# A two-layer hybrid decoder step on eight cores: a new order of all engines in a mixer step, earlier feed-forward loads, and some norms finished in the next layer

### What is the reference?

```python
proj = x @ w_in                                     # [q | f | i | g | B | C | h], 512 columns each
log_f = logaddexp(log(lb), log1p(-lb) + log_sigmoid(f)); k = 1 - exp(log_f)
# per head, S is 128 x 128:  S_t = diag(f_t) S_{t-1} + k_t (x) i_t ;  o_t = S_t^T silu(q_t)
o = o * rsqrt(mean(o * o) + 1e-6) * onorm_g * silu(g)
yc = B * conv3(C * h)                               # causal depthwise convolution of width 3
x = layer_norm(alpha * x + concat(o, yc) @ w_out)
x = layer_norm(alpha * x + square(relu(x @ w_ff1)) @ w_ff2)
```

### What does the change do?

**PE, mixer step.** `values(0)` moves between the forget and the query products, `values(1)` between the two query products. The first state product moves up to the place between the third and the fourth convolution products. In the sample step the products with the sample's states begin later.

**ScalarE, mixer step.** The copy of the second state (`state_copy(l, s, 1)`) leaves the end of the step and comes in the next step behind the first forget; the values are copied ahead of the queries; queries come ahead of keys. **VectorE:** the older block's `add_state(1)` goes behind the first forget; queries go ahead of the older block's outputs; `add_state(0)` goes from the end of the step to the third channel of the convolution. **POOL:** the first query's exponent goes ahead of the second keys; in the sample step the last four states are loaded behind an affine.

**Feed-forward.** The first weight pair is issued in the last mixer step. The sample states go with items 3 to 18. SyncE loads the first two of them right behind the transposes. In layer 1 the sample tile is the last unit. In the last group, the norm of a unit's last tile goes into the next unit's `gate`, behind two of its squared tiles. The affines of tiles 12 to 15 of layer 0 move from the end of that layer to step 0 of layer 1 on POOL. At the end, VectorE applies the affine of tiles 13, 15 and 16. The first weight loads of the kernel come in the order `f`, `values`, `q`.

```diff
-ITEMS = [(gi, u) for gi in range(len(GROUPS)) for u in range(len(UNITS))]
-END = 15
+ITEMS = [[(gi, u) for gi in range(len(GROUPS)) for u in order] for order in ((0, 1, 2, 3, 4), (0, 1, 2, 4, 3))]
+NITEM = len(ITEMS[0])
+ENDS = [15, NPT]
+SG0 = 3
...
             old("o", 1)
+            e.wait_ge(*d_win[2].at(l))
+            values(l, k, s, 0)
             e.wait_ge(*d_win[0].at(l))
             q(0)
             old("ms", 0)
             if s != SAMPLE:
+                values(l, k, s, 1)
                 q(1)
             old("ms", 1)
-            e.wait_ge(*d_win[2].at(l))
-            values(l, k, s, 0)
-            if s != SAMPLE:
-                values(l, k, s, 1)
-            else:
-                sample_outputs(l, k, 0, 4)
...
             gate_c_h(l, k, s, 2)
+            if s != SAMPLE:
+                state_product(l, s, 0)
             gate_c_h(l, k, s, 3)
...
             else:
-                state_product(l, s, 0)
                 g(0)
...
-                if 1 <= it <= 16:
-                    group_product(l, it - 1)
+                if SG0 <= it < SG0 + 16:
+                    group_product(l, it - SG0)
...
             forget(l, k, s, 0)
+            if p1:
+                state_copy(l, prv, 1)
             if p0:
                 square(l, k, prv, 0)
             if both:
                 forget(l, k, s, 1)
             if p1:
                 square(l, k, prv, 1)
+            values(l, k, s, 0)
+            queries(l, s, 0)
             keys(l, k, s, 0)
-            queries(l, s, 0)
             if p0:
                 root(l, k, prv, 0)
+            query_scale(l, s, 0)
             if both:
+                queries(l, s, 1)
                 keys(l, k, s, 1)
-                queries(l, s, 1)
-            query_scale(l, s, 0)
+                values(l, k, s, 1)
...
                 output_gate(l, s, 1)
-                state_copy(l, s, 1)
...
+                    if late is not None and ci == 0 and fc == 1:
+                        norm(l, 1, late)
...
+            forget(l, k, s, 0)
             if p1:
                 add_state(l, prv, 1)
-            forget(l, k, s, 0)
             if both:
                 forget(l, k, s, 1)
+            queries(l, k, s, 0)
             if p0:
                 output(l, prv, 0)
-            queries(l, k, s, 0)
+            if both:
+                queries(l, k, s, 1)
             if p1:
                 output(l, prv, 1)
-            if both:
-                queries(l, k, s, 1)
...
             conv_taps(l, k, s, 2)
+            if both:
+                add_state(l, s, 0)
+            conv_u(l, k, s, 3)
             conv_mix(l, k, s, 2)
-            conv_u(l, k, s, 3)
...
-            if both:
-                add_state(l, s, 0)
             output_gate(l, k, s, 0)
...
+            query_exponent(l, s, 0)
             if both:
                 keys(l, k, s, 1)
-            query_exponent(l, s, 0)
...
                 query_exponent(l, s, 1)
+            if k == NSTEP - 1:
+
+                e.wait_ge(*p_q.at(l, s, 1))
+                load_f1(l, 0)
+                load_f2(l, 0)
...
+            if l and k == 0:
+
+                affine(0, 1, 12)
+                affine(0, 1, 13)
...
+            if l and k == 0:
+                affine(0, 1, 14)
+                affine(0, 1, 15)
...
-            e.wait_ge(*p_q.at(l, LAST, 1))
-            load_f1(l, 0)
-            load_f2(l, 0)
             affine(l, 0, 2 * prv)
...
+            for g in range(2):
+                e.dma_start(out=S0f[g], in_=sh[l, g]).then_inc(*d_s0[g].next(l, g))
             e.wait_ge(*g_st.at(l, LAST, "end", 1))
             e.dma_start(out=hp[l], in_=A).then_inc(*d_hp.next(l))
```

More of the change, by code:

```diff
@@ L867, in scalar_program @@
             root(l, k, prv, 1)
+            late = None
             gate(l, 0)
@@ L870, in scalar_program @@
             norm(l, 0, 2 * prv + 1)
-            for it, (gi, u) in enumerate(ITEMS):
-                if it + 1 < len(ITEMS):
-                    gate(l, it + 1)
+            for it, (gi, u) in enumerate(ITEMS[l]):
+                if it + 1 < NITEM:
+                    gate(l, it + 1, late)
+                    late = None
                 if gi == len(GROUPS) - 1:
                     tile0, ntl = UNITS[u]
-                    for i in range(tile0, tile0 + ntl):
+                    for i in range(tile0, tile0 + ntl - 1):
                         norm(l, 1, i)
+                    late = tile0 + ntl - 1
+                    if it + 2 >= NITEM:
+                        norm(l, 1, late)
+                        late = None
     def vector_program(e):
@@ L1082, in gather @@
         def gather(l, it):
-            gi, u = ITEMS[it]
+            gi, u = ITEMS[l][it]
             tile0, ntl = UNITS[u]
-            end = l == DEPTH - 1 and it == len(ITEMS) - 1
+            end = l == DEPTH - 1 and gi == len(GROUPS) - 1
             for i in range(tile0, tile0 + ntl):
@@ L1101, in gather @@
                         centre(l, 1, i - 1)
-                        if end and i % 2 == 0:
+                        if end and i - 1 == 13:
                             affine(l, 1, i - 1)
@@ L1105, in gather @@
                 centre(l, 1, tile0 + ntl - 1)
-                if end:
+                if end and tile0 + ntl - 1 in (15, NPT):
                     affine(l, 1, tile0 + ntl - 1)
@@ L1129, in vector_program @@
             mask_keys(l, 0)
-            for it in range(len(ITEMS)):
-                if 1 <= it <= 16:
-                    group_sum(l, it - 1)
-                    if it < 16:
-                        mask_keys(l, it)
+            for it in range(NITEM):
+                if SG0 <= it < SG0 + 16:
+                    group_sum(l, it - SG0)
+                    if it - SG0 < 15:
+                        mask_keys(l, it - SG0 + 1)
                 gather(l, it)
@@ L1243, in step @@
                 load_states(l, k + 1, 4, 6)
+            if l and k == 0:
+                affine(0, 1, 12)
+                affine(0, 1, 13)
             if p0:
                 affine(l, 0, 2 * prv)
+            if not both:
+                load_states(l, k, 12, 16)
             if both:
@@ L1257, in gpsimd_program @@
         load_x(0, ORDER[0][0])
-        load_win(0, 1)
-        load_win(0, 0)
+        for b in (1, 2, 0):
+            load_win(0, b)
         e.memset(ones_s, 1.0 / 128.0)
@@ L1267, in gpsimd_program @@
         made(e.memset(RMS.rearrange("p (a b) -> p a b", b=8)[:, :, 0:1], 0.0), "all")
-        for b in (2, 5, 6):
+        for b in (5, 6):
             load_win(0, b)
@@ L1389, in sync_program @@
             e.dma_start(out=LNB, in_=ln_b[1][l:l + 1, :].to_broadcast([128, D])).then_inc(*d_ln.next(l, 1))
-            for g in range(16):
-                if g >= 2:
-                    e.wait_ge(*g_s0.at(l, g - 2))
-                    e.dma_start(out=hs[l, g - 2], in_=S0f[g % 2]).then_inc(*d_sn[g % 2].next(l, g - 2))
-                    e.wait_ge(*d_sn[g % 2].at(l, g - 2))
+            for g in range(2, 16):
+                e.wait_ge(*g_s0.at(l, g - 2))
+                e.dma_start(out=hs[l, g - 2], in_=S0f[g % 2]).then_inc(*d_sn[g % 2].next(l, g - 2))
+                e.wait_ge(*d_sn[g % 2].at(l, g - 2))
                 e.dma_start(out=S0f[g % 2], in_=sh[l, g]).then_inc(*d_s0[g % 2].next(l, g))
@@ L1403, in sync_program @@
                     turn(l, 1, ORDER[l + 1][k], XTc[k], d_xc[k].next(l + 1, ORDER[l + 1][k]))
-        for tile0, ntl in UNITS:
+        for u in (0, 1, 2, 4, 3):
+            tile0, ntl = UNITS[u]
             for i in range(tile0, tile0 + ntl):
-                if tile0 == 12 and i in (13, 15):
+                if i in (13, 15, NPT):
                     e.wait_ge(*v_ln.at(DEPTH - 1, 1, i, "aff"))
```

39 lines of the change are left out of this document (20 added, 19 removed).

### Where does the old version spend its time?

The page is one execution under the profiler, slowest core; times in us unless marked ns, Lnnn a source line. Parts: engine busy times, 40 slices in busy tenths (PEclk is TensorE's granted clock), DMA queues, the critical chain, the costliest instruction groups (busy, mean ns, idle before and its releaser), DMA issues.

```text
span 1931.6 us, 27923 instructions; the slowest of 8 cores (1908.2 to 1931.6 us)
## 1 busy us (share of the span) xinstructions
PE 1654.1 (86%) x10212; PEld 951.4 (49%) x10212; DVE 894.6 (46%) x1411; ACT 756.0 (39%) x1697; POOL 655.7 (34%) x490
## 2 busy tenths in 40 slices
PE   3887898868499999999969868888368999999995
PEld 2665666543244444444546546666133444444442
DVE  1565677653242222216756655666234422121466
ACT  2443454533134233233246556555222333434222
POOL 3256455542010000007844653445321100100175
PEclk8998999979799999999989899999688999999998
DMA  9723212145733005035620331111755330130022
GB/s 150 170 44 54 69 39 52 48 91 89 164 93 72 28 27 93 6 56 108 123 58 14 46 48 18 23 23 34 114 98 137 82 71 23 42 79 1 12 88 87
DMA packets 96610, 129.23 MB, mean 67 GB/s; under 512 B 57696, under 2 KB 62176, under 8 KB 96480
## 3 DMA queue, kind: packets, MB, share of 16 engines
q0 software_dynamic: 26816, 74.46, 22.7%
q1 hardware_dynamic: 69664, 52.99, 10.0%
HBM read 143.81 MB, written 31.33 MB: 91 GB/s over the span
## 4 chain that ended last, share of the span: by engine, by line
PE 57%; POOL 14%; DVE 13%; DMA 6%; issue 5%; ACT 3%; SPq 1%; POOLq 0%; DVEq 0%; ACTq 0%
PE ps L584 22%; PE ps L612 21%; PE ps L346 8%; PE ps L490 4%; POOL arena L1172 4%; POOL arena L1170 3%; DVE arena L976 2%; DMA arena<-w_in 2%; DMA arena<-w_ff 2%; POOL arena L1191 1%; DVE arena L974 1%; DMA xb<-arena 1%; DVE arena L890 1%; POOL arena L1180 1%; POOL arena L1196 1%
## 5 line engine op out<-in xcount | busy, mean ns | idle before, releaser
L584 PE MATMUL ps<-arena 128*128 128x512 bf16 (+1 forms) x2560 | 485.9, 351 | 51.5 <-DMA arena<-w_ff 44.2
L612 PE MATMUL ps<-arena 128*128 128x512 bf16 x2176 | 485.1, 383 | 52.3 <-DVE arena L1079 52.3
L346 PE MATMUL ps<-arena 128*128 128x256 bf16 (+1 forms) x3456 | 414.1, 282 | 107.9 <-DVE arena L947 70.4
L346 PEld LDWEIGHTS ps<-arena 128*128 128x128 bf16 x3456 | 337.0, 104 | 163.2 <-issue 116.3
L847 ACT ACTIVATE ps<-ps 128x512 f32<-128x512 f32 (+1 forms) x320 | 166.5, 520 | 573.7 <-PE ps L584 573.6
L584 PEld LDWEIGHTS ps<-arena 128*128 128x128 bf16 x2560 | 232.9, 99 | 299.7 <-issue 58.9
L612 PEld LDWEIGHTS ps<-arena 128*128 128x128 bf16 x2176 | 213.1, 99 | 306.6 <-issue 63.0
L1096 DVE TENSOR_TENSOR arena<-ps,arena 128x512 f32<-128x512 f32 x272 | 185.6, 688 | 290.0 <-PE ps L612 290.0
L1170 POOL TENSOR_TENSOR arena<-arena 128x1024 f32<-128x1024 f32 x66 | 161.2, 2443 | 412.7 <-DVE arena L890 412.4
L1311 POOL TENSOR_TENSOR arena<-arena 128x512 f32<-128x512 f32 x32 | 34.5, 1079 | 450.6 <-DVE arena L1079 450.6
L1079 DVE TENSOR_TENSOR arena<-ps,arena 128x512 f32<-128x512 f32 x32 | 22.1, 692 | 331.3 <-PE ps L594 262.7
(11 more groups left out here) (115 smaller groups left out, 1586.8 us busy)
## 6 DMA issues: line engine op xcount, KB each, us to landing
arena<-w_ff POOLq DMA_DIRECT2D x32, 1024.0 KB, 14.5
arena<-w_in POOLq DMA_DIRECT2D x14, 1024.0 KB, 18.3
xb<-arena POOLq DMA_DIRECT2D x51, 256.0 KB, 3.0
arena<-xp SPq DMA_DIRECT2D x8, 1024.0 KB, 7.8
arena<-sh SPq DMA_DIRECT2D x32, 256.0 KB, 2.7
hs<-arena SPq DMA_DIRECT2D x32, 256.0 KB, 2.0
yp<-arena SPq DMA_DIRECT2D x16, 512.0 KB, 2.6
arena<-xpt POOLq DMA_DIRECT2D x8, 512.0 KB, 8.3
```

What stands on the lines that cost most here:

```text
L346: ins = e.matmul(ps_out, lhsT=w[:, dk, cols], rhs=xt[:, dk, 0:n], start=dk == 0, stop=dk == 7)
L584: ins = e.matmul(psum[b][:, 0:n], lhsT=F1[c % 4][:, dk, fc * 128:(fc + 1) * 128], rhs=xt, start=dk == 0, stop=dk == 7)
L612: ins = e.matmul(psum[b][:, 0:512], lhsT=HID[it % 2][:, ci * 4 + fk, j * 128:(j + 1) * 128], rhs=F2[c % 4][:, fk, half * 512:(half + 1) * ...
```

### How long did it take before?

| | |
|---|---|
| time, median of 3 runs (lowest, highest) | 1932.79 us (1929.82, 1940.65) |
| profiled execution: its time, the span of its slowest core | 1933.18 us, 1931.6 us |
| spans of the eight cores | 1908.2 to 1931.6 us |
| PE busy, PEld busy | 86%, 49% |
| DVE, ACT, POOL busy | 46%, 39%, 34% |

### What was predicted before the run?

TensorE, busy 86% of the span, was taken as the bound, so only its waits could be won. From 1933.2 us the terms -75.3 (feed-forward starts), -2, -8, 0 and +3.4 gave 1851, range 1816 to 1884.

### What happened to the run time?

Faster: a run takes 3.2% less time than it did.

The changed kernel takes 1871.72 us (median of 4 runs, 1868.53 to 1881.04) against 1935.94 of the kernel before in the runs beside it: ratio 0.968 with a 95% interval of 0.963 to 0.973, 64 us less. The forecast was 1851, its range 1816 to 1884.

What follows compares the result with a forecast made beforehand.

Steps and rivals of the forecast that it cites:

- feed-forward start, layer 0: Start of layer 0's feed-forward: weight and state-sum waits of 45.9 us go, a token wait of 7.8 comes; net 38.1 gained.
- feed-forward start, layer 1: Start of layer 1's feed-forward: waits of 50.6 us go, a token wait of 13.4 comes; net 37.2 gained.
- late norm: Feed-forward one-tile item: two products squared ahead of the norm shorten PE's 7.4 us of waits; 2 us gained, both layers.
- start of layer 1: First keys of layer 1 start sooner with four affines moved behind the exponents, less meetings with convolution taps; 8 us gained.
- mixer steps: Reordered mixer steps: earlier forget scan and clock gains against a late add; taken as 0, bounds -31 to +18 us.
- the end: Behind PE's last product: the single tile's sums, statistics and affine come last on VectorE; 3.4 us lost, bounds -2 and +5.
- F: Start of the first forget scan on VectorE in a mixer step; forecast to move 1.5 us forward.
- the mixer pays: Rival: in mixer steps the add behind the forget costs more than the earlier scan gains; +25 us, 1876, chance 0.20.
- The mixer wins: Rival: the wait for the outputs stays short or costs no clock, each step falls to 42.9 us; 1820, chance 0.18.
- Slower than before: Rival: outputs, values, queries and ScalarE all wait on the add, from 5.9 us per step on; 1949 at 7, chance 0.04.
- The moved loads help: Denies the rival that PE still waits 44.2 us for feed-forward weights because POOL's issue is late; about 1895, chance 0.04.
- not as late as in the old trace: Denies the rival that PE stands for the last token transposes as long as in the old trace; 1895 us, chance 0.06.

Runs made afterwards that it cites:

- loads_behind: Changed kernel with tile 15's affine and store ahead of the second weight pair, and second and third pairs waiting for the last transpose; 1842.0 us, ratio 0.949.
- store_first: Changed kernel with the affine and store of tile 15 ahead of the second weight pair's loads on GpSimd; 1885.5 us, ratio 0.972.
- sample_fourth: add_first and loads_behind together, with the sample tile fourth of five units in layer 1 too, its affine back on GpSimd; 1767.3 us, ratio 0.913.
- affines_back: sample_fourth with the affines of tiles 12 to 15 of layer 0 at that layer's end again; 1774.1 us, ratio 0.917.
- add_first: Changed kernel with the copy and add of the older block's second state ahead of the first forget; 1798.1 us, ratio 0.927.
- first_load_back: sample_fourth with the first feed-forward weight pair issued at the end of the mixer again; 1803.5 us, ratio 0.932.

### Why was the prediction right and wrong?

| term (us) | predicted | measured, median of the cores |
|---|---|---|
| feed-forward start, layer 0 | -38.1 | -38.0: 18.1 and 27.5 went, 7.6 came |
| feed-forward start, layer 1 | -37.2 | -27.1: 16.5 and 26.1 went, 15.5 came |
| late norm | -2 | -1.8: 7.4 to 5.6 on the slowest cores |
| start of layer 1 | -8 | -6.2; with the old step -8.9; undone on the best version 8.0 |
| mixer steps | 0 | +19.1 (to some 3), of which 14 with the new step's order |
| the end | +3.4 | +1.6 |

**The feed-forward starts** went by the mechanism that was given, in layer 0 with its size too. There every link holds: the store was issued 16.5 us behind the end of the projection (437.23 + 6.9) and landed 13.95 later, the transpose took 15.04, and PE stood 9.45 on this core and 7.6 in the median, against 7.8 forecast. loads_behind and store_first show the cause that was given: the loads ahead of the store, not its own length. One bound did not hold: a store of its usual 3.0 was to bring the gain to 93.5, but in store_first it took 3.1 and the transpose behind it 32.7, and the kernel lost 14 us. The loads had to wait for the transpose too.

In layer 1 the term was 10 us too large. 8 of these are in two rows that I took for the kernel's. The wait of 26.4 for `w_ff` in the earlier trace rows is core 2's alone; on the other seven cores the trace before has 14.8 to 17.6. PE's timelines of core 2 and, for the highest of the seven, core 4:

```profile
1393.97 9.79 PE L584 MATMUL ps<-arena 128*128 128x512 bf16 x32 [26.40 <-DMA arena<-w_ff]
1390.56 8.59 PE L584 MATMUL ps<-arena 128*128 128x512 bf16 x32 [17.55 <-DMA arena<-w_ff]
```

Against the median this is 9.9 too much, of which core 2's shorter wait for the sum (24.2, median 26.1) takes 1.9 back. The other 2 are in the tokens, which came 45.1 us behind the projection, as in layer 0 (45.6), not the 41.0 that I took from the old layer 1.

**The start of layer 1** was right in size. The taps beside the affines did pay. VectorE in step 0 of layer 1:

```profile
948.91 2.62 DVE L986 SCALAR_TENSOR_TENSOR arena<-arena 128x256 f32<-128x256 f32 x1 [0.64 <-ACT arena L755]
...
966.71 2.47 DVE L988 SCALAR_TENSOR_TENSOR arena<-arena 128x256 f32<-128x256 f32 x1
```

Five of the eight taps took 2.05 to 2.62 us instead of 0.48. That agrees with the rule that the Trainium skill states (SBUF — State Buffer, Who interferes with whom): the pair of ports that VectorE shares with GpSimd is an exclusive lock. The sum that the prediction drew from it, a gain of only -1 to 5, is not what came: 6.2 us are gained, and 8 to 9 with the step's own order undone or repaired. On sample_fourth the same five taps pay (2.06 to 2.61 us); in affines_back seven of the eight take 0.48 to 0.49 and one 1.15, and still its layer 1 starts 8.0 us later. So most of what the five taps paid fell into slack, as the forecast of 8 had it.

**The mixer steps** are the step that failed: "From there to the next F the work of VectorE and ScalarE decides, not PE", and the 0 taken for it. Up to the convolution products the working holds. The first forget scan starts 5.38 us behind the forget products in layer 1 (1196.69 - 1191.31) against 6.90 before, the 1.5 forecast. The add came at F + 3.7 and PE moved at F + 4.7 (4.9 forecast). The convolution products came at F + 15.9 (16 forecast for the low clock). But behind them PE has 26.0 us to the next forget products (1238.63 - 1212.61), of which it waits 1.5. It is PE that decides, so every microsecond by which these products are late lengthens the step. And "before it was 13.6" is layer 0's row, used for both layers: in layer 1 the old products came at F + 12.4 (1243.02 - 1230.65):

```profile
1230.65 2.14 DVE L925 TENSOR_TENSOR_SCAN arena<-arena 128x512 f32<-128x512 bf16 x1 [2.23 <-ACT arena L664]
1243.02 3.30 PE L346 MATMUL ps<-arena 128*128 128x256 bf16 x16 [4.36 <-DVE arena L947]
```

So layer 1 pays 15.9 - 12.4 - 1.5 = 2.0 a step, and there the regular steps grew by 1.8 to 3.0. In layer 0 they grew by 0.9 to 1.6 in the medians: in the step from 283.73 to 330.11 on core 1 the products came at F + 17.05, 3.5 later than before, and 1.1 of the clock lost behind them came back. The 45.5 us of the earlier trace rows are those of half the cores; cores 0, 1, 3 and 6 took some 44 before. The mechanism was in the text, as the rival that the mixer pays (1876, chance 0.20). I judged its sign by the bounds, at zero, where the trace of layer 1 already carried 2 us a step.

The 4.1 us at the start of the kernel belong here too: add_first, with the new order of the first weight blocks, is back at the old 90.4, so that order costs nothing, as forecast.

**What the terms leave.** They add up to -52, the stages to -57 and the median core's span to -58. Some 3 of the difference are in layer 1's feed-forward part: the products behind its two stands took 2.7 and 3.0 us longer than at full clock before, 1.2 and 1.7 after (slowest cores). The rest I have not traced. The time fell by 64 us, as it is that of the slowest core in other executions; no run takes these 6 us apart.

**The rivals.** The mixer pays: yes, by 14 us of the 25 given to it. That its 1876 lies near the 1871.7 is partly chance, as 10 us of the miss lie in layer 1's feed-forward start, which that rival left as forecast; and the time is within the range because the range took this rival in. The mixer wins (42.9 a step): not with this order, but add_first reaches 41 with the same PE work, so the objection "the idle time must stand somewhere" was wrong. Slower than before would have needed 5.9 us a step; the worst step pays 3. The moved loads help (first_load_back). The tokens were down at 489.7 and 1411.9, not as late as in the old trace (499.7 and 1451.5).

**The slowest core.** Its 1879.5 us hold a stand of 8.6 us that the other seven do not have, and the profiled execution lies 9 us above the median of the runs. It is told under the hardware below; no term of the sum could hold it. Before, core 2's longer weight wait had the same part.

### What carries over to other kernels?

When a step is reordered, look for the one short instruction that another engine waits for (0.68 us here) and put it into a hole its engine has anyway: ahead of the forget scan it was free, behind it, it cost 5 us of PE and 2.6 more in the lower clock. Whether a delay shows is decided by the engine that fills the rest of the step, so count that engine's idle time behind the delayed work before a term is set to zero. A small transfer on the path (store, transpose) wants the large loads behind its landing, not merely behind its issue; and a wait that is read from the slowest core has to be compared with the other cores before it goes into a sum.

### What did the runs show of the hardware?

**PE stood between equal products where an instruction packet came late.** PE's timeline of core 1 after, in the output-gate products of layer 1's last mixer step, and the only instruction packet that landed there, between 1336 and 1338 us (count, MB, share of 16 engines):

```profile
1330.46 1.04 PE L348 MATMUL ps<-arena 128*128 128x256 bf16 x8
1340.12 4.66 PE L348 MATMUL ps<-arena 128*128 128x256 bf16 x24 [8.63 <-issue]
```

```profile
q8 instruction: 1, 0.02, 2.9%
```

PE stands between the 8th and the 9th of 32 equal products, waiting for nothing that the profile names. Stands of 2.9 to 12.3 us of this kind are in the profiles of five kernels (eight of their 40 cores), all near the end of a mixer, while the first feed-forward weights and the transposes are on the way. In all eight a packet of the instruction queue comes some 2 us ahead of PE's next product, and the one before it came 41 to 51 us earlier. On the seven cores of the changed kernel that do not stand, the packets at this place are 27 to 40 us apart. In the kernel before and the eight other experiments no core shows such a stand. The Trainium skill (Runtime: NRT & Kernel Launch, Instruction fetch mechanics) says that an engine's instructions are fetched in blocks of 16 KiB over a DMA queue of their own, at a cost that is mostly hidden. The packets here are of that size (0.02 MB). If they are the cause, the cost was not hidden on these eight cores. No experiment was made on it alone, so the cause is argued from the coincidence and not shown.

**A transfer's time is that of its company.** The same 256 KB store took 3.0 to 3.1 us ahead of the loads and 13.9 behind two of them; the same transpose 4.8, 15.0 and 32.7 us with none, two and four megabytes issued around it.
